# A streaming encoder's last layer norm: VectorE centres and applies gamma out of PSUM, ScalarE scales, GpSimd adds beta, VectorE finishes three tiles

## The diff under test

VectorE now reads each tile out of PSUM once more in one pass, (x - mean) times gamma, which needs the mean and not yet the deviation; PSUM is free after it. For tiles 0 to 5 ScalarE then multiplies the row by 1/deviation and GpSimd adds beta; for tiles 6 to 8 VectorE does both in one pass. ScalarE takes the statistics of tiles 1, 3, 5, 7 and 8, its squares now from the copy in SBUF. There are five rows for results. The new `act_steps` and the vector queue give each engine's order.

```diff
     BEFORE = {2: 0, 3: 1, 4: 2, 5: 3, 8: 4}
     PIECE = [0, 0, 1, 1, 2, 2, 3, 3, 3]
     NT = len(TT)
-    ROWS = 4
-    BY_ACT = [1, 3]
-    BY_DVE = [0, 2, 4, 5, 6, 7, 8]
-    BY_POOL = 1
-    SCALED = [0, 1, 2, 3, 4, 5, 6, 8]
+    ROWS = 5
+    BY_ACT = [1, 3, 5, 7, 8]
+    BY_DVE = [0, 2, 4, 6]
+    BY_POOL = 6
...
         high = c.at(c.DN_RAW, f"{name}_high", [P, 2, D])
-        self.rows = [low[:, 0, :], low[:, 1, :], high[:, 0, :], high[:, 1, :]]
+        self.passed, extra = c.at(c.X_OPS, f"{name}_passed", [P, D]), c.at(c.X_OPS + 4 * D, f"{name}_extra", [P, D])
+        self.rows = [low[:, 0, :], low[:, 1, :], high[:, 0, :], high[:, 1, :], extra[:]]
...
             if t < self.BY_POOL:
                 sp.wait_ge(self.pool_shifted, t + 1)
             else:
-                sp.wait_ge(self.shifted, t + 1 - self.BY_POOL)
+                sp.wait_ge(self.finished, t + 1 - self.BY_POOL)
...
-            pe.wait_ge(self.norm, self.BEFORE[t] + 1)
+            pe.wait_ge(self.centred, self.BEFORE[t] + 1)
...
-    def scale(self, pool, t):
-        n = TT[t][1]
-        if t == 0:
-            pool.wait_ge(self.gb_in, 32)
-        pool.wait_ge(self.norm, t + 1)
-        row = self.rows[t % self.ROWS]
-        pool.tensor_tensor(row[0:n, :], row[0:n, :], self.gam[0:n, :], ALU.mult).then_inc(self.scaled, 1)
-        if t < self.BY_POOL:
-            pool.wait_ge(self.scaled, t + 1)
-            pool.tensor_tensor(row[0:n, :], row[0:n, :], self.bet[0:n, :], ALU.add).then_inc(self.pool_shifted, 1)
...
         act.wait_ge(self.turned, t + 1)
         if i == 0:
-            act.wait_ge(self.eps_set, 1)
             act.wait_ge(self.f.mm, self.f.at(self.f.LAST, 1, 6, 1))
         else:
             act.wait_ge(self.squares, i)
-        act.activation(self.passed[:], self.psA[t][:], ACT.Copy, accum_out=self.total[:, t:t + 1]).then_inc(self.summed, 1)
+        act.activation(self.passed[0:n, :], self.psA[t][0:n, :], ACT.Copy, accum_out=self.total[0:n, t:t + 1]).then_inc(self.summed, 1)
         act.wait_ge(self.summed, i + 1)
-        act.activation(self.minus_mean[:, t:t + 1], self.total[:, t:t + 1], ACT.Copy, scale=-1.0 / D).then_inc(self.mean_done, 1)
+        act.activation(self.minus_mean[0:n, t:t + 1], self.total[0:n, t:t + 1], ACT.Copy, scale=-1.0 / D).then_inc(self.mean_done, 1)
...
-        act.activation(self.passed[:], self.psA[t][:], ACT.Square, bias=self.minus_mean[:, t:t + 1],
-                       accum_out=self.squared[:, t:t + 1]).then_inc(self.squares, 1)
+        act.activation(self.passed[0:n, :], self.passed[0:n, :], ACT.Square, bias=self.minus_mean[0:n, t:t + 1],
+                       accum_out=self.squared[0:n, t:t + 1]).then_inc(self.squares, 1)
...
-    def normalise(self, act, t):
+    def scale(self, act, t):
         n = TT[t][1]
-        R = self.ROWS
-        act.wait_ge(self.bias_done, t + 1)
-        if t == 2:
-
-            act.wait_ge(self.f.wlo_done, self.f.weights(self.f.LAST, self.f.OPERANDS))
-        if t >= R:
-            act.wait_ge(self.out_done[t % R], 16 * self.stored(t - R))
-        act.activation(self.rows[t % R][0:n, :], self.psA[t][0:n, :], ACT.Identity, bias=self.nb[0:n, t:t + 1],
-                       scale=self.rstd[0:n, t:t + 1]).then_inc(self.norm, 1)
-
-    def act_step(self, act, s):
-        if s not in self.BY_ACT:
-            self.deviation(act, s)
-        if s + 1 in self.BY_ACT:
-            self.act_mean(act, s + 1)
-        if s in self.BY_ACT:
-            self.act_deviation(act, s)
-        self.normalise(act, s)
+        act.wait_ge(self.centred, t + 1)
+        act.wait_ge(self.recip, t + 1)
+        row = self.rows[t % self.ROWS]
+        act.activation(row[0:n, :], row[0:n, :], ACT.Copy, scale=self.rstd[0:n, t:t + 1]).then_inc(self.scaled, 1)
+
+    def act_steps(self, act):
+        self.deviation(act, 0)
+        for t in (0, 2):
+            self.act_mean(act, t + 1)
+            self.act_deviation(act, t + 1)
+            self.scale(act, t)
+            self.scale(act, t + 1)
+            self.deviation(act, t + 2)
+        self.scale(act, 4)
+        self.act_mean(act, 5)
+        self.act_deviation(act, 5)
+        self.scale(act, 5)
+        self.act_mean(act, 7)
+        self.deviation(act, 6)
+        self.act_deviation(act, 7)
+        self.act_mean(act, 8)
+        self.act_deviation(act, 8)
+
+
...
-    def factors(self, dve, t):
+    def centre(self, dve, t):
+
+        n = TT[t][1]
+        R = self.ROWS
+        if t == 0:
+            dve.wait_ge(self.gb_in, 32)
+        if t == 2:
+
+            dve.wait_ge(self.f.wlo_done, self.f.weights(self.f.LAST, self.f.OPERANDS))
+        if t >= R:
+            dve.wait_ge(self.out_done[t % R], 16 * self.stored(t - R))
+        if t in self.BY_ACT:
+            dve.wait_ge(self.mean_done, self.BY_ACT.index(t) + 1)
+            mean, op = self.minus_mean[0:n, t:t + 1], ALU.add
+        else:
+            dve.wait_ge(self.aggr, self.BY_DVE.index(t) + 1)
+            mean, op = self.mv[0:n, t, 0:1], ALU.subtract
+        dve.scalar_tensor_tensor(out=self.rows[t % R][0:n, :], in0=self.psA[t][0:n, :], scalar=mean, in1=self.gam[0:n, :],
+                                 op0=op, op1=ALU.mult).then_inc(self.centred, 1)
+
+    def invert(self, dve, t):
         n = TT[t][1]
         dve.wait_ge(self.sqrt, t + 1)
         dve.reciprocal(self.rstd[0:n, t:t + 1], self.sd[0:n, t:t + 1]).then_inc(self.recip, 1)
+
+    def finish(self, dve, t):
+        n = TT[t][1]
+        dve.wait_ge(self.centred, t + 1)
         dve.wait_ge(self.recip, t + 1)
-        mean, sign = (self.minus_mean[:, t:t + 1], 1.0) if t in self.BY_ACT else (self.mv[0:n, t, 0:1], -1.0)
-        dve.scalar_tensor_tensor(out=self.nb[0:n, t:t + 1], in0=mean, scalar=sign,
-                                 in1=self.rstd[0:n, t:t + 1], op0=ALU.mult, op1=ALU.mult).then_inc(self.bias_done, 1)
-
-    def scale_by_dve(self, dve, t):
+        row = self.rows[t % self.ROWS]
+        dve.scalar_tensor_tensor(out=row[0:n, :], in0=row[0:n, :], scalar=self.rstd[0:n, t:t + 1], in1=self.bet[0:n, :],
+                                 op0=ALU.mult, op1=ALU.add).then_inc(self.finished, 1)
+
+
+
+    def shift(self, pool, t):
         n = TT[t][1]
-        dve.wait_ge(self.norm, t + 1)
+        if t == 0:
+            pool.wait_ge(self.gb_in, 32)
+        pool.wait_ge(self.scaled, t + 1)
         row = self.rows[t % self.ROWS]
-        dve.tensor_tensor(row[0:n, :], row[0:n, :], self.gam[0:n, :], ALU.mult).then_inc(self.dve_scaled, 1)
-
-    def shift(self, dve, t):
-        n = TT[t][1]
-        if t == self.BY_POOL:
-            dve.wait_ge(self.gb_in, 32)
-        if t in self.SCALED:
-            dve.wait_ge(self.scaled, self.SCALED.index(t) + 1)
-        else:
-            dve.wait_ge(self.dve_scaled, 1)
-        row = self.rows[t % self.ROWS]
-        dve.tensor_tensor(row[0:n, :], row[0:n, :], self.bet[0:n, :], ALU.add).then_inc(self.shifted, 1)
+        pool.tensor_tensor(row[0:n, :], row[0:n, :], self.bet[0:n, :], ALU.add).then_inc(self.pool_shifted, 1)
...
-        for t in range(ln.NT):
-            ln.act_step(act, t)
+        ln.act_steps(act)
...
-        for t in ln.SCALED:
-            ln.scale(pool, t)
+        for t in range(ln.BY_POOL):
+            ln.shift(pool, t)
...
             f.sums(dve, L, x, f.DOWN_LAST)
-            if x == 19:
-                ln.factors(dve, 1)
-            if x == 27:
-                ln.factors(dve, 3)
             if x in (11, 19, 27):
-                ln.moments(dve, (x - 11) // 4)
-            if x in (12, 21, 29):
-                ln.factors(dve, (x - 11) // 9 * 2)
-            if x in (25, 28):
-                ln.shift(dve, 1 if x == 25 else 2)
-        for t in range(5, ln.NT):
-            ln.moments(dve, t)
-            if t < 7:
-                ln.shift(dve, t - 2)
-            ln.factors(dve, t)
-        ln.shift(dve, 5)
-        ln.scale_by_dve(dve, 7)
-        for t in range(6, ln.NT):
-            ln.shift(dve, t)
+                t = (x - 11) // 4
+                ln.moments(dve, t)
+                ln.centre(dve, t)
+            if x in (12, 20, 28):
+                ln.invert(dve, (x - 12) // 4)
+            if x in (15, 24):
+                t = 1 if x == 15 else 3
+                ln.centre(dve, t)
+            if x in (17, 26):
+                ln.invert(dve, 1 if x == 17 else 3)
+        ln.centre(dve, 5)
+        ln.moments(dve, 6)
+        ln.centre(dve, 6)
+        ln.invert(dve, 5)
+        ln.invert(dve, 6)
+        ln.centre(dve, 7)
+        ln.finish(dve, 6)
+        ln.invert(dve, 7)
+        ln.finish(dve, 7)
+        ln.centre(dve, 8)
+        ln.invert(dve, 8)
+        ln.finish(dve, 8)
```

More of the change, by code:

```diff
@@ L1018, in __init__ @@
         high = c.at(c.DN_RAW, f"{name}_high", [P, 2, D])
-        self.rows = [low[:, 0, :], low[:, 1, :], high[:, 0, :], high[:, 1, :]]
+        self.passed, extra = c.at(c.X_OPS, f"{name}_passed", [P, D]), c.at(c.X_OPS + 4 * D, f"{name}_extra", [P, D])
```

(36 more changed lines are left out.)

## The program it belongs to

```python
def layer_norm(x, g, b):
    xf = x.astype(jnp.float32)
    mu = jnp.mean(xf, -1, keepdims=True)
    var = jnp.mean(jnp.square(xf - mu), -1, keepdims=True)
    y = (xf - mu) * lax.rsqrt(var + LN_EPS)
    return (y * g.astype(jnp.float32) + b.astype(jnp.float32)).astype(x.dtype)

def swiglu(x, wg, wu, wd):
    return (jax.nn.silu(x @ wg) * (x @ wu)) @ wd

def ffn_step(h, g, b, wg, wu, wd):
    return layer_norm(ALPHA * h + 0.5 * swiglu(h, wg, wu, wd), g, b)
...
    hp = ffn_step(hp, ln3_g[l], ln3_b[l], ffn2_wg[l], ffn2_wu[l], ffn2_wd[l])
    hs = ffn_step(hs, ln3_g[l], ln3_b[l], ffn2_wg[l], ffn2_wu[l], ffn2_wd[l])
```

## The kernel as it stood

| | us |
|---|---|
| median of 3 runs | 2613.5 (2613.48 to 2614.03) |
| the profiled execution, whole | 2611.1 |
| its span in the profile | 2609.4 |
| 2545.0 to 2582.6 (the last down projection): TensorE busy, VectorE busy | 31.25, 25.13 |
| 2582.6 to 2605.6 (after it): TensorE busy, VectorE busy | 2.84, 19.68 |
| the same stretch: ScalarE busy, GpSimd busy | 6.57, 13.54 |
| 2605.6 to 2609.4 (last store): all four engines busy | 0 |

### One profiled run, no edit

How to read it: one execution, slowest core, us unless ns; L and a number is a source line. 1 busy time by engine, 2 the same in 40 slices (tenths; PEclk the granted TensorE clock), 3 DMA queues, 4 the chain that set the end, 5 groups by cost and what they waited for, 6 DMA issues and landing times. The chain is left out here.

```text
span 2609.4 us, 51593 instructions
## 1 busy us (share of the span) xinstructions
PE 2520.9 (97%) x18852; PEld 2474.6 (95%) x18852; DVE 1543.6 (59%) x3476; ACT 976.3 (37%) x1957; POOL 747.5 (29%) x526
## 2 busy tenths in 40 slices
PE   8999999999999999999989988999999999999995
PEld 8999999999989999999988887998899999999995
DVE  5444444444464899999646675556744444444446
ACT  5333333333354653222535664114533333333333
POOL 3433333333311112212111222121243333333334
PEclk9999999999999999999989989999999999999998
DMA  3111111111222112222230004331011111111111
GB/s 116 50 49 48 48 48 48 48 48 48 57 69 67 29 33 74 92 91 92 75 102 2 9 1 126 108 92 33 17 49 49 48 48 48 48 48 48 48 65 67
DMA packets 150365, 149.37 MB, mean 57 GB/s; under 512 B 20784, under 2 KB 137104, under 8 KB 150240
## 3 DMA queue, kind: packets, MB, share of 16 engines
q1 hardware_dynamic: 146784, 134.48, 16.9%
q10 hardware_dynamic: 3456, 13.17, 1.2%
HBM read 123.82 MB, written 23.79 MB: 57 GB/s over the span
## 5 line engine op out<-in xcount | busy, mean ns | idle before, releaser
L611 PE MATMUL ffn_ps<-ffn_xh,ffn_wh 128*128 128x268 f32 x2240 | 640.0, 286 | 0.0
L612 PE MATMUL ffn_ps<-ffn_xl,ffn_wh 128*128 128x268 f32 x2240 | 639.8, 286 | 0.0
L613 PE MATMUL ffn_ps<-ffn_xh,ffn_wl 128*128 128x268 f32 x2240 | 639.7, 286 | 0.0
L459 POOL TENSOR_TENSOR ffn_wl<-ffn_raw,ffn_wh 128x512 fp32r<-128x512 f32 x240 | 304.4, 1290 | 509.9 <-ACT ffn_wh L455 509.9
L611 PEld LDWEIGHTS ffn_ps<-ffn_xh,ffn_wh 128*128 128x128 f32 x2240 | 422.0, 188 | 0.0
L612 PEld LDWEIGHTS ffn_ps<-ffn_xl,ffn_wh 128*128 128x128 f32 x2240 | 421.4, 188 | 0.0
L613 PEld LDWEIGHTS ffn_ps<-ffn_xh,ffn_wl 128*128 128x128 f32 x2240 | 421.2, 188 | 0.0
L72 PE MATMUL ffn_ps<-ffn_hid_hi,ffn_wh 128*128 128x268 f32 x1408 | 405.2, 288 | 0.5 <-DVE y L727 0.3
L73 PE MATMUL ffn_ps<-ffn_hid_lo,ffn_wh 128*128 128x268 f32 x1408 | 404.4, 287 | 0.0
L74 PE MATMUL ffn_ps<-ffn_hid_hi,ffn_wl 128*128 128x268 f32 x1408 | 402.4, 286 | 0.0
L731 DVE TENSOR_TENSOR y<-y,ffn_ps 128x268 f32<-128x268 f32 x640 | 265.9, 431 | 144.2 <-PE ffn_ps L74 143.8
(11 more groups left out here) (349 smaller groups left out, 4574.2 us busy)
## 6 DMA issues: line engine op xcount, KB each, us to landing
ffn_raw<-in_ffn_wu SPq DMA_DIRECT2D x22, 1024.0 KB, 5.3
ffn_raw_dn<-in_ffn_wd SPq DMA_DIRECT2D x22, 1024.0 KB, 4.9
ffn_raw<-in_ffn_wg SPq DMA_DIRECT2D x20, 1024.0 KB, 5.3
ixp_raw<-in_w_in SPq DMA_DIRECT2D x39, 512.0 KB, 3.8
spill<-y ACTq DMA_DIRECT2D x24, 536.0 KB, 2.7
mo_sig<-spill SPq DMA_DIRECT2D x64, 134.0 KB, 3.3
y_spill<-y SPq DMA_DIRECT2D x4, 1072.0 KB, 5.9
y<-y_spill SPq DMA_DIRECT2D x4, 1072.0 KB, 9.3
```

The lines of the kernel that those rows point to most:

```text
L459: pool.tensor_tensor(self.operand(self.w_lo, idx, idx >= 14), self.source(idx), self.operand(self.w_hi, idx, idx >= 14).bitcast(F32), ALU. ...
L611: pe.matmul(out, hi[:, k, :], x_hi[:, k, :], start=k == 0 and o in (0, 1, 2), stop=False, skip_group_check=True)
L612: pe.matmul(out, hi[:, k, :], x_lo[:, k, :], start=False, stop=False, skip_group_check=True)
L613: mm = pe.matmul(out, lo[:, k, :], x_hi[:, k, :], start=False, stop=k == 3, skip_group_check=True)
```

## Measured

The edit saved 0.62% of the run time.

The changed kernel takes 2596.12 us (median of 4 runs, 2592.92 to 2599.29), the kernel before 2613.77 us in the same series (2613.48 to 2614.08): ratio 0.9938, 95% interval 0.9925 to 0.9950, so 13 to 20 us less. The profiled execution took 2598.5 us, with a span of 2596.7 us.

What follows compares the result with a forecast made beforehand. TensorE and VectorE alternating were taken to bound the kernel up to the last sum, then VectorE's queue and waits. Gains of 7 and 8 us, minus 1 for handovers: 2613.5 - 14 = 2599.5 us, range 2595.5 to 2604.5.

Steps and rivals of the forecast that it cites:

- Centring passes of 1.2 us, not stretched: VectorE, down projection and tail: each centring pass takes 1.2 us, undisturbed by GpSimd, as the PSUM-reading sums were not stretched.
- The strongest case for a slower kernel: VectorE's nine PSUM and three finishing passes stretched from 1.2 to 3.1 us: 23 us more, about 2622 us; slower chance 0.02.
- The last sum 7 us earlier: Down projection: with two delays removed, the last sum lands near 2575.5 us instead of about 2582.6, 7 us earlier.
- The first reason given: Turning tile 3 waited 2.92 us for tile 1's normalisation, which needed the deviation; now it needs only the centring at block 15.
- the small steps: VectorE's small factor steps in the down projection, replaced with two beta passes by five centrings; tail small steps put at 1 us.
- the one wait that was named: TensorE's 2.92 us wait before turning tile 3 in the down projection, said to go.
- The second reason: VectorE's beta pass between blocks 28 and 29 goes: 3.12 us, stretched beside GpSimd, against 1.22 us undisturbed.
- The tail 15 us against 23: After the last sum VectorE needs 15 us instead of 23, 8 us less, with fewer moments and passes.
- the 1 us taken off for handovers: Whole changed part: 1 us subtracted from the 15 us gain for handovers taken too short, leaving 14 us.
- The forecast's terms for the tail: Moments 1.5 us, seven passes 8.5, small steps 1, idle about 3 for tile 6's deviation and 1 to 2 for tile 5's mean.

## Review

### Why the prediction was right, and where it was only roughly so

The forecast was 2599.5 us, in a range of 2595.5 to 2604.5; the kernel took 2596.12 us, against 2613.77 before. Below, the blocks are the time from the first to the last of VectorE's 32 sums, the tail is what follows up to VectorE's end, and the stage is both and the last store.

**The main cause.** VectorE's passes with both inputs in SBUF and GpSimd's passes hold each other up, and in the trace of the changed kernel no such pass of VectorE meets one of GpSimd from the first sum on. With GpSimd's passes in the kernel before cut to 64 of 1,024 columns, and VectorE's work unchanged, the stage fell from 63.17 to 51.40 us, 11.77 us, where the change brings 14.92. (In the 11.77 us are also GpSimd's own shorter passes and 1.5 us of TensorE's time, which goes with the clock, below. The gains told here overlap and do not add up: several runs shorten the same waits.) From the other side, the changed kernel with its centring passes reading SBUF instead of PSUM took 54.99 us in place of 48.25, with single passes of 2.97 to 3.52 us where they had taken 1.28. The Trainium skill, page "SBUF — State Buffer", section "SBUF: two separate sides", says that VectorE and GpSimd share a pair of SBUF ports, that a VectorE operation with two SBUF inputs needs the pair too beside a GpSimd operation that reads SBUF, and that whichever starts first keeps it to its end. The traces agree with that rule: with both inputs in SBUF, a pass of VectorE issued at 2572.33 us against a GpSimd pass of 2572.22 to 2574.60 ended at 2575.68 us, and the passes with one input in PSUM stayed at 1.27 to 1.29 us.

**Centring passes of 1.2 us, not stretched.** The forecast took this from the sums, which read PSUM too and took 0.43 us each also inside GpSimd's passes. Right: 1.27 to 1.28 us each, also inside GpSimd's beta passes. The strongest case for a slower kernel was that all nine, and the three finishing passes, would be stretched to 3.1 us; with the centring passes reading SBUF five of the nine took 1.97 to 3.52 us and the stage grew by 6.74 us, so only the source in PSUM kept that away.

**The last sum 7 us earlier.** Measured 7.34 us (36.41 to 29.07 us from first to last sum): TensorE's waits fell from 6.40 to 0.90 us and its busy time from 30.02 to 28.19. The first reason given, that the centring does not need the deviation and so TensorE's wait of 2.92 us before tile 3 goes, was half of the matter. In the kernel before, moving tile 1's inversion from behind block 19 to behind block 17 alone took the wait down to 0.48 us and the blocks to 33.76 us. And with the inversion in its old place but GpSimd's passes cut short the wait was 1.37 us: about 1.5 us of it was a one-element step of VectorE that had been held up by GpSimd for 1.70 us in place of 0.16, which the forecast had counted among the small steps. In the changed kernel, letting TensorE wait for the scaling in place of the centring cost 3.21 us, but at tiles 2 and 4, not at tile 3. So the early release matters for the new order as a whole, because ScalarE puts the next tile's statistics first, and not for the one wait that was named. The second reason, that the stretched beta pass of 3.12 us goes, was right: with GpSimd's passes cut short this pass took 1.22 us, and TensorE's wait behind it fell from 2.23 to 0.53 us. A part that the forecast did not name at all is TensorE's clock: after the 2.92 us wait 14 matmuls of the kernel before came 0.22 us apart instead of 0.12, at a granted clock of 0.50 (1.2 GHz in place of 2.4), which is 1.4 us. Over the blocks the granted clock was 0.95 before and 1.00 after. That the 7 us came so close to 7.34 is in part luck, since 1.4 us of the 7.34 is this clock.

**The tail 15 us against 23.** Measured 15.11 against 22.87 us. The forecast had VectorE idle for about 3 us for tile 6's deviation and 1 to 2 us for tile 5's mean; the trace has 2.70 and 1.56. These waits cancel most of what moving three tiles' statistics to ScalarE frees: with the statistics back on VectorE the tail took 16.22 us, 1.11 more. It is the passes no longer stretched, and no wait of 2.23 us for a GpSimd pass that had itself been held up to 5.43 us, that shorten the tail: with GpSimd's passes cut short in the kernel before, VectorE's unchanged queue needed 15.88 us, 6.99 us less. Two of the stretched ones were steps of one element a partition (2.10 and 1.66 us in place of 0.16), which the forecast took for small. When GpSimd was kept busy there with two needless passes, two of VectorE's took 3.07 and 3.10 us and the tail grew to 18.73 us.

**Where the number was off.** The step is the 1 us taken off for handovers: the stage gained 14.92 us where the sum had 15, so nothing was owed. That is 0.92 of the 3.38 us between 2599.5 and 2596.12. The rest lies outside the part that was changed and is luck as far as the runs show: the medians are 17.65 us apart, 2.73 us more than the stage gained (0.27 us of it because the kernel before took 2613.77 us and not the 2613.5 that the forecast started from), while in the two profiled executions the first sum started 2.22 us later in the changed kernel, the other way. The kernel before had medians of 2613.77, 2611.09 and 2609.52 us in three series, and single executions of one kernel lie up to 9 us apart. What in the first 2546 us makes an execution longer or shorter was not tried. The forecast's terms for the tail also add up to 15 to 16 us and not to the 15 it used; measured are 10.50 us busy, 4.26 us of waits and 0.35 us of small gaps.

### What to carry to other kernels

When a two-input elementwise pass has to run on VectorE beside GpSimd, let it read one input out of PSUM if the data is there anyway, and leave the passes over SBUF for when GpSimd is done; one operand moved to SBUF cost 6.74 us here, and with GpSimd's passes cut short in the kernel before the stage took 11.77 us less, where the change won 14.92. Read the durations of one-element steps too: a 128x1 operation with two inputs that took 2 us instead of 0.16 was the plainest sign of such a meeting here. And releasing a PSUM buffer by an operation that needs only the mean left ScalarE's order free in the changed kernel, which was worth 3.21 us.

### What the runs showed of the hardware that had not been expected

- VectorE steps with two SBUF inputs of one element a partition are held up like whole passes: 1.70, 2.10 and 1.66 us in the kernel before, 0.16 us each with GpSimd's passes cut short. The reciprocal of the same shape, with one input, took 0.15 to 0.17 us everywhere, also at 2563.88 us of the kernel before, inside GpSimd's pass of 2563.40 to 2565.76.
- The delay is mutual. GpSimd's 48-partition pass took 5.43 us behind VectorE's passes in the kernel before, and still 3.41 us when it had only 64 columns; passes of 128 partitions and 64 columns took 0.32 us undisturbed. In the kernel before it did not get in between VectorE's passes: issued at 2598.83 us, during one of them, it ended at 2604.26, 2.20 us after the last of the two that followed back to back had ended at 2602.06.
- The same stage repeats within 0.01 us between programs that share it (29.07, 29.06 and 29.06 us of blocks in three of them), while whole executions of one program lie up to 9 us apart, in one series with a mean granted clock between 0.984 (2613.22 us) and 0.990 (2603.93 us).
- The granted clock of TensorE did not follow from the idle time before it alone. Ahead of the 24 transposes of tiles 6 to 8 the engine had been idle for 2.23 us in the kernel before and they took 2.84 us at a granted clock of 1.00; with tile 1's inversion moved it had been idle for 2.22 us and they took 4.37 us, at 0.63. What decides was not tried.
